# Deferring the layer-1 adaLN modulation of a two-layer hybrid streaming encoder into the first FFN phase

## Chip, cores and metric

One Trainium2 chip, all 8 NeuronCores, one launch. The batch is split over the cores and every core runs the same program on its own sequences; nothing is exchanged. The metric is the device time of the slowest core, in microseconds (us). The engines are called as in the profile: PE (TensorE matmul), PEld (its weight loads), DVE (VectorE), ACT (ScalarE), POOL (GpSimd), SP (SyncE, here only a queue for DMAs). Each runs its own instructions in program order and waits on semaphores.

## What is computed

Two layers run over each sequence. Each begins its two halves with a modulated norm, and the six modulation vectors of a layer come from one matrix product of the condition `c` with `w_ada`:

```python
mod = (jax.nn.silu(c) @ w_ada + b_ada)[:, None, :]
sh1, sc1, g1, sh2, sc2, g2 = jnp.split(mod, 6, axis=-1)
h = rms_norm(x, norm_mix) * (1 + sc1) + sh1
...
x = x + g1 * mix
h = rms_norm(x, norm_ffn) * (1 + sc2) + sh2
up, ffn_new = causal_dwconv(h @ w_up, ffn_prev, conv_ffn_w, conv_ffn_b)
u, gt = jnp.split(up, 2, axis=-1)
x = x + g2 * ((jax.nn.silu(gt) * u) @ w_down)
```

D_MODEL is 1024, so `w_ada` is 1024 x 6144 float32 in each layer (25.2 MB), and D_FF is 2816. A core has six sequences (two prompts of 2048 tokens, four samples of 16 tokens), so `c` has six columns there. Between the two norms stands a mixer (Mamba-2 heads and sliding-window attention) with its in- and out-projections.

## The kernel before

**Order of the work.** The program is recorded operation by operation by a small helper class: `P.op` and `P.dma` append to the stream of one engine, and semaphore waits follow from which resource was last written or read. So each engine executes in exactly the order in which the Python code runs. All matmuls are recorded by the helper on L208, all `tensor_scalar` on L237 or L240, all DMAs on L110. DMAs that load weights are issued by POOL, since they cast float32 to bfloat16 on the way; such a DMA waits at POOL until its buffer is free, and POOL's later DMAs wait behind it. (The profile gives the sizes of DMAs as they are written, in bfloat16: a "1024 KB" load of `wada` reads 2 MB.)

**Prologue.** Constants, the small vectors `VEC`, `silu(c)` as `CSB` (128 x 8 x 6, bfloat16), then eight loads of `WIN` (the input projection of layer 0). The modulation then runs for both layers (L443 and on): for each layer 12 pieces of 512 columns are loaded alternately into two buffers, WAB0 and WAB1, which lie in `UNI`; for each of the 4 blocks of 128 columns of a piece, 8 matmuls (K in 8 steps, 6 columns wide) accumulate in a PSUM bank, and one `tensor_scalar` adds the bias and writes `MOD[:, l, cc, :]`. A layer ends with 16 `tensor_scalar` that fold the norm's weight into the two scale vectors. `MOD` is one resource for both layers.

**Passes.** After that come four passes: each loads 1024 tokens (two tiles of 512; the last pass also has the samples) into `XT`, runs layer 0 and then layer 1 over them, and stores them. A layer of a pass is: norm of tile 0, mixer of tile 0 with its out-projection (`wout_phase`), the same for tile 1, the second norm of each tile (`norm_stages` with kA=4), and `ffn`. A norm's last stage, `st3`, makes 8 times one `scalar_tensor_tensor` on DVE into one of three rotating buffers `TMPF` (512 float32 per partition) and one ACT from it into `HTB`, the modulated activations.

**FFN.** `ffn(l, tiles, prefetch)` has two halves; each has 11 up steps (22 values of `f` in all), then a down phase with 8 pieces. In up step `f`:

- POOL: `load_wu(l, f + 2)` into `WU[(f + 2) % 3]`, which is the buffer that step `f - 1` read last; then, in the first eight steps, one load of `WIN` for the next layer (`prefetch.pop(0)()`).
- DVE: 6 `tensor_scalar` that build the diagonal matrices of the convolution (`DG`, in `UN2`), then the halo columns.
- PE: for each of the two tiles 16 matmuls (`HTB` with `WU`, 8 for u and 8 for g), followed by the 6 convolution matmuls of the tile before (`part2`, kept in `pending`). That is 44 matmuls of 512 columns per step.

`ffn` doesn't use `TMPF`. The PSUM banks alternate: the first tile's are B_D0, B_D1, B_GS, B_SM, the second's B_Y, B_ST, B_T1, B_T2.

Of the kernel before, what the change touches and what calls it, by code (L numbers as in the profile page):

```python
# [7 lines left out]
BF16 = mybir.dt.bfloat16  # L8
# [161 lines left out]
def build():  # L170
# [29 lines left out]
    with contextlib.ExitStack() as st:  # L200
# [13 lines left out]
        def ACT(out, in_, func, reads, writes, scale=1.0, bias=0.0, accum=None):  # L214
            if accum is None:
                P.op("act", lambda e: e.activation(out=out, in_=in_, func=func, bias=bias, scale=scale),  # L216
                     reads, writes)
            else:
                P.op("act", lambda e: e.activation(out=out, in_=in_, func=func, bias=bias, scale=scale,
                                                   accum_out=accum), reads, writes)  # L220
# [100 lines left out]
        MOD = sb("MOD", [128, 2, 48, 6]); CS = sb("CS", [128, 8, 6]); CSB = sb("CSB", [128, 8, 6], BF16)  # L321

        R = {}
        for n in ("WIN GSB SQN PT1 MIX XS QN KN32 V32 LT PT CONVO CFH "
                  "DTR DTA DT ADT ACS NACS WDEC DTW DECF EACS DECSEL SSQ CONST VEC TVB MOD CS CSB").split():
            R[n] = P.res(n)
        for l in range(2):
# [14 lines left out]
        R_AT = [P.res("AT_%d" % i) for i in range(6)]  # L342
        R_CFFO = [P.res("CFFO%d" % i) for i in range(6)]
        R_WAB = [P.res("WAB0"), P.res("WAB1")]
        R_XDT = [P.res("XDT%d" % i) for i in range(2)]
        R_XW = [P.res("XW%d" % i) for i in range(2)]
        R_XD = [P.res("XD%d" % i) for i in range(2)]
# [8 lines left out]
        def fence():  # L356
            MSET("dve", FEN[:, 0:1], 0.0, ALIASED)
# [75 lines left out]
        P.tag = "mod"  # L433
        WAB = [UNI[:, 0:4096].rearrange("p (k n) -> p k n", k=8), UNI[:, 4096:8192].rearrange("p (k n) -> p k n", k=8)]
        pi = 0
        for l in range(2):
            for piece in range(12):
                buf = pi % 2
                P.dma("pool", WAB[buf], wada_d[l, :, :, piece * 512:(piece + 1) * 512], (), [R_WAB[buf]])
                for cq in range(4):  # L440
                    cc = piece * 4 + cq
                    bank = B_D0 if cc % 2 == 0 else B_D1
                    for k in range(8):  # L443
                        MM(BK[bank][:, 0:6], WAB[buf][:, k, cq * 128:(cq + 1) * 128], CSB[:, k, :],
                           k == 0, k == 7, [R_WAB[buf], R["CSB"]], [BKr[bank]])
                    TS(MOD[:, l, cc, :], BK[bank][:, 0:6], VEC[:, l, 16 + cc:17 + cc], None, ALU.add, None,
                       [BKr[bank], R["VEC"]], [R["MOD"]])
                pi += 1
            for kind, nb in ((1, 0), (4, 8)):
                for k in range(8):  # L450
                    cc = kind * 8 + k
                    TS(MOD[:, l, cc, :], MOD[:, l, cc, :], 1.0, VEC[:, l, nb + k:nb + k + 1], ALU.add, ALU.mult,
                       [R["MOD"], R["VEC"]], [R["MOD"]])

        def load_wo(l, d):
            P.dma("pool", WO[d % 3][:], wout_d[l, :, d, :].rearrange("p (m c) -> p m c", m=8), (), [R_WO[d % 3]])

        def build_dgx(l):
            for c in range(6):
# [11 lines left out]
        def norm_stages(l, t, kA, kS):  # L471
            NT = t.NT
            cs = slice(t.c0, t.c0 + NT)
            s = t.seq
            tg = ("S:" if t.sample else "P:") + ("norm%d" % (1 if kA == 1 else 2))
            NB = B_ST

            def st1():
                old = P.tag; P.tag = tg
                for k in range(8):  # L480
                    ACT(SQN[:, k, :NT], XT[:, k, cs], AF.Square, [R_X[t.idx][k]], [R["SQN"]])
                P.tag = old

            def st2():
                old = P.tag; P.tag = tg
                for k in range(8):
                    MM(BK[NB][:, :NT], ONESB[:], SQN[:, k, :NT], k == 0, k == 7, [R["SQN"], R["CONST"]], [BKr[NB]])
                ACT(BK[NB][:, :NT], BK[NB][:, :NT], AF.Ln, [BKr[NB]], [BKr[NB]], scale=1.0 / 1024, bias=EPS)
                ACT(BK[NB][:, :NT], BK[NB][:, :NT], AF.Exp, [BKr[NB]], [BKr[NB]], scale=-0.5)
                P.tag = old  # L490

            def st3():
                old = P.tag; P.tag = tg
                for k in range(8):
                    tb, tr = tmpf()
                    STT(tb[:, :NT], BK[NB][:, :NT], MOD[:, l, kA * 8 + k, s:s + 1], XT[:, k, cs], ALU.mult, ALU.mult,
                        [BKr[NB], R["MOD"], R_X[t.idx][k]], [tr])
                    ACT(HTB[:, k, cs], tb[:, :NT], AF.Identity, [tr, R["MOD"]], [R_H[t.idx]],
                        bias=MOD[:, l, kS * 8 + k, s:s + 1])
                P.tag = old  # L500
            return [st1, st2, st3]
# [360 lines left out]
        def wout_phase(l, tl, nstages=None):  # L862
            P.tag = ("S:" if tl[0].sample else "P:") + "wout"
            wtag = P.tag
            c_lo = tl[0].c0
            ncol = sum(t_.NT for t_ in tl)
            for d in range(8):
                wo, wor = WO[d % 3], R_WO[d % 3]
                bank = B_D0 if d % 2 == 0 else B_D1
                for m in range(8):  # L870
                    MM(BK[bank][:, :ncol], wo[:, m, :], MIX[:, m, :ncol], m == 0, m == 7, [wor, R["MIX"]], [BKr[bank]])
                if d + 3 < 8:
                    load_wo(l, d + 3)
                if nstages is not None and d in (0, 2, 4):
                    nstages[d // 2]()
                    P.tag = wtag
                for t_ in tl:
                    o0 = t_.c0 - c_lo
                    cs_ = slice(t_.c0, t_.c0 + t_.NT)
                    STT(XT[:, d, cs_], BK[bank][:, o0:o0 + t_.NT], MOD[:, l, 2 * 8 + d, t_.seq:t_.seq + 1], XT[:, d, cs_],  # L880
                        ALU.mult, ALU.add, [BKr[bank], R["MOD"], R_X[t_.idx][d]], [R_X[t_.idx][d]])

        def load_wu(l, f):
            P.dma("pool", WU[f % 3][:], wup_d[l, :, f], (), [R_WU[f % 3]])
# [5 lines left out]
        JT.joint = True; JT.sample = True; JT.NT = 64; JT.c0 = 1024; JT.slot = 2 * 514; JT.idx = 2  # L890
        JT.first = True; JT.last = True; JT.seq = -1

        def ffn(l, tiles_all, prefetch):
            fence()
            pending = []
            tiles = [t_ for t_ in tiles_all if not t_.sample]
            stl = [t_ for t_ in tiles_all if t_.sample]
# [6 lines left out]
            for hf in range(2):  # L904
                P.tag = "ffn_up"
                for fi in range(11):
# [2 lines left out]
                        load_wu(l, f + 2)  # L909
                    if prefetch:  # L910
                        prefetch.pop(0)()
                    wu, wur = WU[f % 3], R_WU[f % 3]
                    dg, dgr = DG[f % 2], R_DG[f % 2]
                    for ug in range(2):
# [85 lines left out]
                for (d, t) in order:  # L1000
                    piece = (hf, d)
                    if piece != prev_piece:
                        wd_step[0] += 1
                        nxt_i = wd_step[0] + 1
                        if nxt_i < len(wd_seq):
                            hf_n, d_n = wd_seq[nxt_i]
                            P.dma("pool", WD[nxt_i % 2][:], wdn_d[l, :, hf_n, d_n], (), [R_WD[nxt_i % 2]])
                        prev_piece = piece
                    n = wd_step[0]
                    wd, wdr = WD[n % 2], R_WD[n % 2]  # L1010
                    NT = t.NT
                    cs = slice(t.c0, t.c0 + NT)
                    bank = it % 8
                    it += 1
                    for fi in range(11):
                        MM(BK[bank][:, :NT], wd[:, fi, :], ACTT[:, fi, cs], fi == 0, fi == 10,
                           [wdr, R_AT[t.idx]], [BKr[bank]])
                    if getattr(t, "joint", False):
                        for t_ in stl:
                            cs_ = slice(t_.c0, t_.c0 + 16)  # L1020
                            o0 = t_.c0 - 1024
                            STT(XT[:, d, cs_], BK[bank][:, o0:o0 + 16], MOD[:, l, 5 * 8 + d, t_.seq:t_.seq + 1], XT[:, d, cs_],
                                ALU.mult, ALU.add, [BKr[bank], R["MOD"], R_X[t_.idx][d]], [R_X[t_.idx][d]])
                        continue
                    STT(XT[:, d, cs], BK[bank][:, :NT], MOD[:, l, 5 * 8 + d, t.seq:t.seq + 1], XT[:, d, cs],
                        ALU.mult, ALU.add, [BKr[bank], R["MOD"], R_X[t.idx][d]], [R_X[t.idx][d]])
            while prefetch:
                prefetch.pop(0)()
            for t in tiles_all:
                if t.last:  # L1030
                    rr = R_CFFO[2] if t.sample else R_CFFO[t.idx]
                    P.dma("sp", cf_o[l, t.seq], CFFO[t.idx].rearrange("p f u k -> p (f u k)"), [rr], [RO])

        for pi_, tiles in enumerate(passes):
# [8 lines left out]
            for l in range(2):  # L1043
# [37 lines left out]
                pf = []  # L1081
                if nxt < 8:
                    pf = [(lambda k=k, ln=nxt % 2: load_win_piece(ln, k)) for k in range(8)]
                ffn(l, tiles, pf)
            for t in tiles:
                P.dma("sp", yT_d[:, :, c0d + t.c0:c0d + t.c0 + t.NT].rearrange("c p t -> p c t"),
                      XT[:, :, t.c0:t.c0 + t.NT], [R_X[t.idx][k] for k in range(8)], [RO])
# [106 lines left out]
```

How the kernel before makes its waits and increments, by code:

```python
        def run(engh, lst):  # L131
            for waits, fn, inc, tag in lst:
                for k, v in waits:
                    engh.wait_ge(sems[k], v)
                if fn is not None:
                    ins = fn(engh)
                    ins.then_inc(sems[inc[0]], inc[1])
                    if TAGS:
                        try:
                            self.tagmap[ins.ins.name] = (tag, [k for k, v in waits])
                        except Exception:
                            pass
```

## Time and profile before

| | us |
|---|---|
| median of 2 runs | 5596.94 (5591.06 to 5602.83) |
| profiled execution | 5590.34 |
| its span, core 1 (the slowest) | 5588.8 |
| spans of the 8 cores | 5542.8 to 5588.8 |
| mean granted TensorE clock | 0.891 to 0.895 of full speed |
| busy on core 1: PE / PEld / DVE / ACT / POOL | 4203.4 / 2159.8 / 2050.4 / 2261.1 / 454.1 |

The profile is one execution on the chip. Its page sums a core's instructions by engine and by group, follows the chain of waits that ended last, and gives the DMA traffic; the trace behind it can be asked for stretches of time. A DMA's row on POOL shows its issue alone; when its data had landed is given as "us to landing". A row of a timeline merges neighbouring instructions of one kind: start, time, engine, line, operation, written and read tiles, shape, count, and in brackets the idle time of the engine before it and what ended it.

### The profile page before, as it was taken

How to read it: one execution, taken by the hardware profiler on the slowest of the kernel's cores; microseconds unless marked ns; L12 is line 12 of the kernel's file. 1: busy time of each engine (PE TensorE's matmuls, PEld its weight loads, DVE VectorE, ACT ScalarE, POOL GpSimd, SP SyncE). 2: the span in 40 equal slices, each digit the busy share in tenths (PEclk: the TensorE clock that was granted, in tenths of full speed). 3: DMA queues.
4: the chain of work that ended last, by engine and by line, in shares of the span. 5: the costliest groups of instructions: out<-in, count | busy, mean ns of one | idle time of the engine just before them, and what ended most of it. 6: DMA issues, size and time to landing. Idle time of an engine off the chain costs nothing.

```text
span 5588.8 us, 82413 instructions; the slowest of 8 cores (5542.8 to 5588.8 us)
## 1 busy us (share of the span) xinstructions
PE 4203.4 (75%) x27016; PEld 2159.8 (39%) x27016; DVE 2050.4 (37%) x5610; ACT 2261.1 (40%) x4609; POOL 454.1 (8%) x735
## 2 busy tenths in 40 slices
PE   0177997789677987799578987797774599774698
PEld 0144444434244444344244444443442344442343
DVE  1144333433243334433343334332444344444343
ACT  0065335632264235522464236422554323654422
POOL 1100000000001000000000000100000000010000
PEclk9988998899889998899789998998885699895799
DMA  8901431143312431153214321245011243010233
GB/s 131 132 11 24 77 52 25 16 84 55 92 17 42 74 57 17 19 85 51 79 16 74 59 38 16 49 73 111 12 18 16 51 68 59 12 24 11 34 56 71
DMA packets 144819, 280.85 MB, mean 50 GB/s; under 512 B 33552, under 2 KB 62096, under 8 KB 144400
## 3 DMA queue, kind: packets, MB, share of 16 engines
q0 software_dynamic: 108432, 235.79, 27.1%
q1 hardware_dynamic: 35968, 39.79, 2.2%
q8 instruction: 224, 3.67, 0.3%
q14 instruction: 195, 1.60, 0.1%
HBM read 491.37 MB, written 20.84 MB: 92 GB/s over the span
## 4 chain that ended last, share of the span: by engine, by line
PE 62%; DMA 11%; DVE 11%; ACT 8%; issue 6%; POOL 1%; DVEq 0%; ACTq 0%; POOLq 0%; SPq 0%
PE bk L208 61%; DMA WD<-wdn 3%; DVE TMPF L232 3%; DMA UNI<-wada 3%; DVE UN L229 2%; ACT UN L216 2%; DMA WO<-wout 2%; DVE TMPF L229 1%; POOL TMPF L813 1%; ACT TMPF L216 1%; DVE DGX L237 1%; DMA yT<-XT 1%; PE bk L212 1%; DMA WIN<-win 1%; ACT SQN L216 1%
## 5 line engine op out<-in xcount | busy, mean ns | idle before, releaser
L208 PE MATMUL bk<-HTB,WU 128*128 128x512 bf16 (+1 forms) x6336 | 1317.0, 362 | 36.6 <-ACT HTB L216 36.6
L223 ACT CAST UN<-bk 128x512 bf16<-128x512 f32 (+1 forms) x792 | 431.5, 545 | 1253.3 <-PE bk L208 568.5
L208 PEld LDWEIGHTS bk<-HTB,WU 128*128 128x128 bf16 x6336 | 577.5, 98 | 718.0 <-issue 64.2
L208 PE MATMUL bk<-UNI,WD 128*128 128x512 bf16 (+1 forms) x3168 | 636.0, 360 | 66.7 <-DMA WD<-wdn 37.9
L232 DVE SCALAR_TENSOR_TENSOR XT<-bk,MOD,XT 128x512 f32<-128x512 f32 (+1 forms) x576 | 328.9, 577 | 686.2 <-PE bk L208 671.1
L208 PE MATMUL bk<-UN 128*128 128x512 bf16 (+1 forms) x2376 | 527.6, 358 | 4.2 <-ACT UN L223 4.1
L232 DVE SCALAR_TENSOR_TENSOR UNI<-bk,VEC,UN 128x512 bf16<-128x512 f32 (+1 forms) x396 | 276.4, 699 | 590.2 <-PE bk L208 555.5
L208 PEld LDWEIGHTS bk<-UNI,WD 128*128 128x128 bf16 x3168 | 283.3, 98 | 419.3 <-issue 106.4
L216 ACT ACTIVATE SQN<-XT 128x512 bf16<-128x512 f32 (+1 forms) x384 | 188.2, 490 | 542.3 <-DVE XT L232 294.7
L208 PE MATMUL bk<-HTB,WIN 128*128 128x512 bf16 (+1 forms) x2112 | 385.6, 327 | 0.0
L208 PE MATMUL bk<-MIX,WO 128*128 128x512 bf16 (+1 forms) x1152 | 265.0, 387 | 133.4 <-DMA WO<-wout 46.6
L208 PE MATMUL bk<-WIN,HTB 128*128 128x136 bf16 (+3 forms) x1152 | 231.2, 367 | 116.9 <-ACT HTB L216 87.6
L208 PEld LDWEIGHTS bk<-UN 128*128 128x128 bf16 x2376 | 215.9, 97 | 257.0 <-issue 7.2
L232 DVE SCALAR_TENSOR_TENSOR TMPF<-bk,MOD,XT 128x512 f32<-128x512 f32 (+1 forms) x384 | 221.9, 578 | 238.8 <-ACT bk L216 184.8
L237 DVE TENSOR_SCALAR UN<-IDB,VEC 128x128 bf16<-128x128 bf16 x1056 | 266.9, 253 | 99.3 <-DVE UN L237 5.4
L216 ACT ACTIVATE UN<-bk,VEC 128x512 f32<-128x512 f32 (+1 forms) x396 | 257.0, 649 | 113.4 <-PE bk L208 112.7
L216 ACT ACTIVATE HTB<-TMPF,MOD 128x512 bf16<-128x512 f32 (+1 forms) x384 | 224.0, 583 | 96.7 <-DVE TMPF L232 74.3
L208 PEld LDWEIGHTS bk<-HTB,WIN 128*128 128x128 bf16 x2112 | 170.7, 104 | 183.4 <-issue 39.3
L216 ACT ACT_TABLE_LOAD x66 | 84.7, 1283 | 343.0 <-PE bk L208 301.2
L208 PEld LDWEIGHTS bk<-MIX,WO 128*128 128x128 bf16 x1152 | 108.2, 105 | 281.8 <-issue 190.6
L229 DVE TENSOR_TENSOR MIX<-bk,TMPF 64x256 bf16<-64x256 f32 (+1 forms) x272 | 111.6, 410 | 282.5 <-PE bk L208 180.4
L110 POOL DMA_DIRECT2D WU<-wup x176 | 93.3, 531 | 1465.1 <-PE bk L208 1454.7
(167 smaller groups left out, 5209.7 us busy)
## 6 DMA issues: line engine op xcount, KB each, us to landing
WU<-wup POOLq DMA_DIRECT2D x176, 512.0 KB, 5.6
WD<-wdn POOLq DMA_DIRECT2D x128, 352.0 KB, 4.7
WO<-wout POOLq DMA_DIRECT2D x144, 256.0 KB, 4.8
WIN<-win POOLq DMA_DIRECT2D x64, 514.0 KB, 7.7
UNI<-wada POOLq DMA_DIRECT2D x24, 1024.0 KB, 14.2
XT<-xT SPq DMA_DIRECT2D x8, 2048.0 KB, 12.8
yT<-XT SPq DMA_DIRECT2D x8, 2048.0 KB, 7.8
ssmT<-HT SPq DMA_DIRECT2D x12, 128.0 KB, 1.7
```

The source lines that it names most:

```text
L110: return eng.dma_start(out=out, in_=in_)
L208: P.op("pe", lambda e: e.matmul(out, lhsT=lhsT, rhs=rhs, start=start, stop=stop, skip_group_check=skip), reads, writes)
L212: P.op("pe", lambda e: e.transpose(out, in_, ident), reads, writes)
L216: P.op("act", lambda e: e.activation(out=out, in_=in_, func=func, bias=bias, scale=scale), reads, writes)
L223: P.op("act", lambda e: e.copy(out=out, in_=in_), reads, writes)
L229: P.op("dve", lambda e: e.tensor_tensor(out=out, in0=in0, in1=in1, op=op), reads, writes)
L232: P.op("dve", lambda e: e.scalar_tensor_tensor(out=out, in0=in0, scalar=scalar, in1=in1, op0=op0, op1=op1), reads, writes)
L237: P.op(eng, lambda e: e.tensor_scalar(out=out, in0=in0, scalar1=s1, scalar2=None, op0=op0), reads, writes)
L813: P.op("pool", lambda e, a=t1[:QB, :], b_=szb[:QB, :]: e.tensor_tensor(out=a, in0=a, in1=b_, op=ALU.mult), [t1r, szr], [t1r])
```

## The change

The modulation of layer 0 stays in the prologue. That of layer 1 is cut into 48 closures, one for each block of 128 columns, and a 49th for the 16 folding operations. They are given to the first `ffn` of the program (pass 0, layer 0), which runs three of them at the start of each up step `f`, after the loads of `WU` and `WIN` and ahead of everything else of the step: 48 blocks in the steps 0 to 15, and the folding in step 16. A block has a load of its own, 128 columns wide, into one of the three `TMPF` buffers, and all use the bank B_T2. The resource `MOD` is split in two, one for each layer.

```diff
-        for l in range(2):
+        for l in range(1):
             for piece in range(12):
...
+        def mod_deferred(l):
+            cl = []
+            for cc in range(48):
+                def fn(cc=cc):
+                    old_tag = P.tag
+                    P.tag = "mod"
+                    i = cc % 3
+                    stg = TMPF[i][:].bitcast(BF16).rearrange("p (k n) -> p k n", k=8)
+                    P.dma("pool", stg, wada_d[l, :, :, cc * 128:(cc + 1) * 128], (), [R_TMPF[i]])
+                    bank = B_T2
+                    for k in range(8):
+                        MM(BK[bank][:, 0:6], stg[:, k, :], CSB[:, k, :], k == 0, k == 7, [R_TMPF[i], R["CSB"]], [BKr[bank]])
+                    TS(MOD[:, l, cc, :], BK[bank][:, 0:6], VEC[:, l, 16 + cc:17 + cc], None, ALU.add, None,
+                       [BKr[bank], R["VEC"]], [RMOD[l]])
+                    P.tag = old_tag
+                cl.append(fn)
...
+            def fin():
+                for kind, nb in ((1, 0), (4, 8)):
+                    for k in range(8):
+                        cc = kind * 8 + k
+                        TS(MOD[:, l, cc, :], MOD[:, l, cc, :], 1.0, VEC[:, l, nb + k:nb + k + 1], ALU.add, ALU.mult,
+                           [RMOD[l], R["VEC"]], [RMOD[l]])
+            cl.append(fin)
+            return cl
...
-        def ffn(l, tiles_all, prefetch):
+        def ffn(l, tiles_all, prefetch, extra=None):
             fence()
+            extra = extra or []
...
                     if prefetch:
                         prefetch.pop(0)()
+                    for _ in range(3):
+                        if extra:
+                            extra.pop(0)()
                     wu, wur = WU[f % 3], R_WU[f % 3]
...
-                ffn(l, tiles, pf)
+                ffn(l, tiles, pf, mod_deferred(1) if (pi_ == 0 and l == 0) else None)
```

The diff moves instructions on three engines. On POOL, in the up steps 0 to 2 of the first FFN, there stand before (`WU`, `WIN`: weight buffers; `wup`, `win`: the tensors they are loaded from):

```order
L110 DMA WU<-wup 128x2048
L110 DMA WIN<-win 128x2056
L110 DMA WU<-wup 128x2048
L110 DMA WIN<-win 128x2056
L110 DMA WU<-wup 128x2048
L110 DMA WIN<-win 128x2056
```

And after the change, in the up steps 0 and 1 (`wada` is `w_ada`, one row of it a load of 128 columns for each of 8 steps of K):

```order
L110 DMA WU<-wup 128x2048
L110 DMA WIN<-win 128x2056
L110 DMA TMPF<-wada 128x8x128 x3
L110 DMA WU<-wup 128x2048
L110 DMA WIN<-win 128x2056
L110 DMA TMPF<-wada 128x8x128 x3
```

Three loads of `wada` now stand between the `WIN` load of a step and the `WU` load of the next; from step 8 on they follow the `WU` load directly, and in the prologue 12 loads of `wada` are left of 24.

On PE, from the end of up step 0 of the first FFN on, there stand before (`UN` holds the convolution's input and diagonals, `HTB` the activations):

```order
L208 MATMUL bk<-UN 128x512 x6
L208 MATMUL bk<-HTB,WU 128x512 x16
L208 MATMUL bk<-UN 128x512 x6
L208 MATMUL bk<-HTB,WU 128x512 x16
L208 MATMUL bk<-UN 128x512 x6
```

And after the change (`CSB` is silu(c), `TMPF` the staged block of `w_ada`):

```order
L208 MATMUL bk<-UN 128x512 x6
L208 MATMUL bk<-CSB,TMPF 128x6 x24
L208 MATMUL bk<-HTB,WU 128x512 x16
L208 MATMUL bk<-UN 128x512 x6
L208 MATMUL bk<-HTB,WU 128x512 x16
L208 MATMUL bk<-UN 128x512 x6
L208 MATMUL bk<-CSB,TMPF 128x6 x24
```

In each of 16 up steps 24 small matmuls stand ahead of the step's own 44, behind the convolution matmuls of the step before. On DVE, three `tensor_scalar` into `MOD` stand in the same way ahead of the six that build `DG`.

## Rows read from the trace of the kernel before

**Rows 1.** Chain that ended last, 60 to 300 us: start, us, what

```profile
90.91 14.04 DMA UNI<-wada
105.19 0.52 PE bk L208 x15
106.94 0.49 issue
107.43 15.75 DMA UNI<-wada
```

**Rows 2.** Timeline, end of the modulation of layer 0 and of layer 1

```profile
170.82 5.68 DVE L240 TENSOR_SCALAR MOD<-MOD,VEC 128x6 f32<-128x6 f32 x16
...
272.33 5.29 DVE L240 TENSOR_SCALAR MOD<-MOD,VEC 128x6 f32<-128x6 f32 x16
```

**Rows 3.** Windows: us, busy PE, PEld, DVE, ACT, POOL, PEclk, DMA share, GB/s

```profile
83.00:178.00 95.00, 15.31 (x384) 13.25 (x384) 14.80 (x64) 0.00 (x0) 10.48 (x12) 1.00 1.00 132
178.00:278.00 100.00, 18.80 (x392) 14.27 (x392) 14.45 (x65) 2.45 (x3) 11.94 (x16) 1.00 0.96 132
574.50:641.00 66.50, 66.50 (x310) 30.04 (x309) 23.00 (x77) 26.63 (x44) 7.40 (x14) 1.00 0.67 112
```

**Rows 4.** Timeline, POOL and PE around the start of up steps 2 and 3

```profile
583.32 1.46 PE L208 MATMUL bk<-UN 128*128 128x512 bf16 x6
584.09 0.53 POOL L110 DMA_DIRECT2D WU<-wup  x1 [8.48 <-PE bk L208]
584.61 0.54 POOL L110 DMA_DIRECT2D WIN<-win  x1
584.62 3.61 PE L208 MATMUL bk<-HTB,WU 128*128 128x512 bf16 x16
...
593.53 0.53 POOL L110 DMA_DIRECT2D WU<-wup  x1 [8.38 <-PE bk L208]
```

**Rows 5.** DMA issues in 584:593.5: KB each, us from issue to landing

```profile
WIN<-win POOLq DMA_DIRECT2D x1, 514.0 KB, 8.2
WU<-wup POOLq DMA_DIRECT2D x1, 512.0 KB, 5.4
```

**Rows 6.** DMA in 3872.8:3873.4, amid the one load of `CFH`, 176-byte packets

```profile
DMA packets 540, 0.09 MB, mean 158 GB/s; under 512 B 540, under 2 KB 540, under 8 KB 540
```

**Rows 7.** DMA in 100:160, loads of `wada`, 1024-byte packets

```profile
DMA packets 7902, 8.00 MB, mean 133 GB/s; under 512 B 126, under 2 KB 7899, under 8 KB 7899
```

**Rows 8.** Timeline, PE, two blocks' matmuls in the prologue

```profile
270.20 0.56 PE L208 MATMUL bk<-CSB,UNI 128*128 128x6 bf16 x16 [9.38 <-DMA UNI<-wada]
```

**Rows 9.** Timeline, ACT and PE at the first matmuls after the norm

```profile
567.35 0.72 ACT L216 ACTIVATE HTB<-TMPF,MOD 128x512 bf16<-128x512 f32 x1 [0.20 <-DVE FEN L244]
568.22 5.77 PE L208 MATMUL bk<-HTB,WU 128*128 128x512 bf16 x16 [6.09 <-ACT HTB L216]
573.82 1.46 PE L208 MATMUL bk<-UN 128*128 128x512 bf16 x6
```

**Rows 10.** Windows (columns as in rows 3), PE after two idle times

```profile
286.00:290.00 4.00, 3.24 (x29) 3.27 (x30) 0.63 (x3) 1.42 (x4) 0.00 (x0) 0.50 0.02 6
292.00:293.00 1.00, 1.00 (x4) 0.40 (x3) 0.56 (x4) 0.12 (x1) 0.00 (x0) 0.64 0.00 0
...
570.00:571.00 1.00, 1.00 (x4) 0.33 (x3) 0.02 (x1) 0.73 (x2) 0.00 (x0) 0.50 0.00 0
573.00:574.00 1.00, 1.00 (x6) 0.45 (x5) 0.00 (x0) 0.00 (x0) 0.00 (x0) 1.00 0.00 0
```

**Rows 11.** Timeline, POOL and PE at up step 11, behind the down phase

```profile
710.58 0.53 POOL L110 DMA_DIRECT2D WD<-wdn  x1 [6.07 <-PE bk L208]
711.10 0.55 POOL L110 DMA_DIRECT2D WU<-wup  x1
714.62 7.07 PE L208 MATMUL bk<-HTB,WU 128*128 128x512 bf16 x32
```

**Rows 12.** DMA issues in 710:715: KB each, us from issue to landing

```profile
WU<-wup POOLq DMA_DIRECT2D x1, 512.0 KB, 6.6
WD<-wdn POOLq DMA_DIRECT2D x1, 352.0 KB, 4.6
```

**Rows 13.** Timeline, PE, between the norm and the first mixer

```profile
286.76 3.79 PE L208 MATMUL bk<-WIN,HTB 128*128 128x136 bf16 x32 [11.49 <-ACT HTB L216]
```

More of the change, by code:

```diff
@@ L323, in build @@
         R = {}
-        for n in ("WIN GSB SQN PT1 MIX XS QN KN32 V32 LT PT CONVO CFH "
+        for n in ("WIN MOD1 GSB SQN PT1 MIX XS QN KN32 V32 LT PT CONVO CFH "
                   "DTR DTA DT ADT ACS NACS WDEC DTW DECF EACS DECSEL SSQ CONST VEC TVB MOD CS CSB").split():
@@ L344, in build @@
         R_WAB = [P.res("WAB0"), P.res("WAB1")]
+        RMOD = [R["MOD"], R["MOD1"]]
         R_XDT = [P.res("XDT%d" % i) for i in range(2)]
@@ L496, in st3 @@
                     STT(tb[:, :NT], BK[NB][:, :NT], MOD[:, l, kA * 8 + k, s:s + 1], XT[:, k, cs], ALU.mult, ALU.mult,
-                        [BKr[NB], R["MOD"], R_X[t.idx][k]], [tr])
-                    ACT(HTB[:, k, cs], tb[:, :NT], AF.Identity, [tr, R["MOD"]], [R_H[t.idx]],
+                        [BKr[NB], RMOD[l], R_X[t.idx][k]], [tr])
+                    ACT(HTB[:, k, cs], tb[:, :NT], AF.Identity, [tr, RMOD[l]], [R_H[t.idx]],
                         bias=MOD[:, l, kS * 8 + k, s:s + 1])
@@ L880, in wout_phase @@
                     STT(XT[:, d, cs_], BK[bank][:, o0:o0 + t_.NT], MOD[:, l, 2 * 8 + d, t_.seq:t_.seq + 1], XT[:, d, cs_],
-                        ALU.mult, ALU.add, [BKr[bank], R["MOD"], R_X[t_.idx][d]], [R_X[t_.idx][d]])
+                        ALU.mult, ALU.add, [BKr[bank], RMOD[l], R_X[t_.idx][d]], [R_X[t_.idx][d]])
         def load_wu(l, f):
@@ L1022, in ffn @@
                             STT(XT[:, d, cs_], BK[bank][:, o0:o0 + 16], MOD[:, l, 5 * 8 + d, t_.seq:t_.seq + 1], XT[:, d, cs_],
-                                ALU.mult, ALU.add, [BKr[bank], R["MOD"], R_X[t_.idx][d]], [R_X[t_.idx][d]])
+                                ALU.mult, ALU.add, [BKr[bank], RMOD[l], R_X[t_.idx][d]], [R_X[t_.idx][d]])
                         continue
                     STT(XT[:, d, cs], BK[bank][:, :NT], MOD[:, l, 5 * 8 + d, t.seq:t.seq + 1], XT[:, d, cs],
-                        ALU.mult, ALU.add, [BKr[bank], R["MOD"], R_X[t.idx][d]], [R_X[t.idx][d]])
+                        ALU.mult, ALU.add, [BKr[bank], RMOD[l], R_X[t.idx][d]], [R_X[t.idx][d]])
             while prefetch:
                 prefetch.pop(0)()
+            while extra:
+                extra.pop(0)()
             for t in tiles_all:
```

## The prediction

> **What bounds the kernel now.** I read the chain of waits first. In the prologue it shows one pattern, a dozen microseconds or more of "DMA UNI<-wada" and then half a microsecond of matmuls, twelve times over for 24 pieces, as two are in flight [rows 1]. The windows say the same in totals: in either layer's stretch PE is busy for 15 to 19 us of 95 to 100, the DMA engines for 96 to 100%, at 132 GB/s [rows 3]. So the prologue is a stream of loads and nothing else. The two ends of a layer's modulation are on DVE: layer 0 is folded at 170.82 + 5.68 = 176.50 us, layer 1 at 272.33 + 5.29 = 277.62 us [rows 2]. The first mixer follows only then; its first matmuls start at 286.76 [rows 13].
>
> Then the place to which the work goes, the up steps of the first FFN. There the windows show the opposite: PE busy for 66.50 of 66.50 us at full clock (1.00, 2.4 GHz), the DMA engines for 67% [rows 3]. An up step lasts 593.53 - 584.09 = 9.4 us, from one issue of a `WU` load to the next [rows 4]. Here every wait of PE is time.
>
> **The removed part.** Twelve loads, 384 small matmuls and 64 DVE operations leave the prologue. What followed the second folding now follows the first, with the same norm behind it: 277.62 - 176.50 = **101.1 us saved**. That is 1.8% of the time, and also the most that the change can give: even if the moved work cost nothing, the result would be within 2%, about what a measurement of this kernel can tell from no change.
>
> **The added part: when can a block's data be there?** The three loads of step f stand on POOL behind the `WU` load of that step, which needs the buffer that step f-1 reads. In the trace this load goes out at 584.09, and PE enters the step at 584.62 [rows 4]; it is the release of the buffer by the last up matmul of step f-1 that frees POOL. PE now meets, at the entry of the step, 24 matmuls that read the three blocks. So POOL can issue the three loads only about when PE asks for them. The three `TMPF` buffers are free much earlier, right after step f-1's small matmuls, but the order on POOL makes no use of that. Step f's loads are never earlier than 0.5 us before PE needs them, and PE stands through their whole way, behind the big loads that were issued first.
>
> *Landing.* From the issue of `WU`, the `WIN` load has landed at 0.5 + 8.2 = 8.7 us, `WU` alone at 5.4 us [rows 4, 5]. So 512 KB behind other traffic cost 8.7 - 5.4 = 3.3 us, and a lone load has 5.4 - 3.3 = 2.1 us that don't depend on size.
>
> *Price of a block.* No row shows a load of this form: 256 KB written in 1024 pieces of 256 bytes, read in pieces of 512. Nearest below it are the 176-byte packets of `CFH`: 540 in 0.6 us, so 1024 in 1.1 us if their number counts, or 262 KB at 158 GB/s = 1.7 us if bytes count [rows 6]. Above it are the prologue's packets of 1024 bytes: 7902 in 60 us, so 1024 of them in 7.8 us, but their bytes pass at 133 GB/s, which makes 2.0 us for 262 KB [rows 7]. Both byte rates lie close together though the packets differ by a factor of six, so I go by bytes, at the rate of the same tensor with all cores loading, and add a tenth for the shorter pieces: **2.2 us a block, 6.6 us for three**. Ends kept for the range: 1.1 and 7.8 us.
>
> The Trainium skill ("DMA: Bandwidth & Descriptors", section "Anatomy of one DMA") fits such a load as 2.0 us plus its bytes at 436 GB/s. Its fixed part agrees with the 2.1 us above; its rate does not, since rows 6 and 7 show 158 and 133. By its rate three blocks would take 1.8 us.
>
> *Behind the landing.* The last block's 8 matmuls and the wake-up take about 0.5 us (16 took 0.56 us [rows 8]); the first two blocks' matmuls run while the third travels. The entry without the change was 0.5 us behind the issue of `WU`, which takes the same amount off.
>
> *The clock.* After an idle 6.09 us the first 16 matmuls took 5.77 us instead of 3.61 [rows 9, 4], with the granted clock at 0.50 (1.2 GHz) and back at 1.00 only at 573 [rows 10]: 2.2 us lost. After 11.49 us idle [rows 13] the clock stayed at 0.50 from 286 until within 292 to 293 [rows 10], some 5.9 us, so 2.9 us lost. PE will idle about 11 to 15 us in each step and busy itself for 9.4: I take **2.4 us** a step, with 0 and 2.9 as ends.
>
> **The sum by steps.**
> - Steps 1 to 7, with a `WIN` load: 8.7 + 6.6 + 0.5 - 0.5 + 2.4 = 17.7 us each, 7 times: 123.9.
> - Steps 8 to 15 without it, except 11: 5.4 + 6.6 + 0.5 - 0.5 + 2.4 = 14.4 each, 7 times: 100.8.
> - Step 11 comes out of the down phase: `WU` is issued at 711.10 and lands 6.6 us later, PE entered at 714.62 [rows 11, 12]. The blocks are there at 711.1 + 6.6 + 6.6 + 0.5 = 724.8; 10.2 late, with the clock 12.6.
> - Step 0: `WU` and `WIN` have long been issued; the blocks wait for `TMPF`, which the second norm reads until 568.1 [rows 9]. First issue about 567, three blocks at 567 + 2.1 + 6.6 + 0.5 = 576.2. Tile 0's up matmuls, done in the shadow of the norm before, now follow: 5.8 us at the low clock, then 3.5 for tile 1: 585.5, against 573.8: 11.7.
> - Step 16: 16 folding operations, 5.3 us on DVE [rows 2], ahead of the diagonals that PE needs some 8 us into the step: 1.
>
> In all 250.0 us. Hidden and priced at nothing: the 48 `tensor_scalar` (0.2 us each, beside PE's up matmuls), the later `WU`, `WIN` and `WD` loads, which have more time than before, and the change of resource. The 384 matmuls are in the waits. The bank B_T2 is free at the entry of a step, since the `part2` that uses it comes after the step's first tile.
>
> Net: 250.0 - 101.1 = +148.9. Against the profiled execution (5590.3 us, of which 5588.8 is the span): **5739 us, +2.7%**. The median of the runs before lies 6.6 us above that execution; the same difference on it would give 5746.
>
> **Rivals.**
>
> 1. *The loads hide (not slower).* If POOL got the blocks out in the step before, three blocks and two big loads would be 6.6 + 2 x 3.3 = 13.2 us of traffic against 9.4 of PE for steps 1 to 7, some 4 us of wait, and none later; with 24 small matmuls (three times 0.3 us) everywhere: 8 x 4 + 16 x 0.9 = 46, so 5535 us, within 2%. For it: the DMA engines idle for a third of these steps [rows 3]. Against it: the order on POOL, shown above. The kernel isn't slower as long as the wait per step is below 101.1 / 16 = 6.3 us.
> 2. *Cheap blocks (within 2%).* At 1.1 us a block, 48 x 1.1 = 53 us less: 5686 us. For it: short packets at the highest rate seen [rows 6]. Against: `wada` itself never went above 133 GB/s as a mean [rows 7]. The rate of the Trainium skill named above would give 48 x 1.6 = 77 us less: 5662 us. A clock that stays full would take off another 36.
> 3. *Dear blocks (slower by far).* If each of the 1024 pieces costs as much as one of the prologue's [rows 7], a block takes 7.8 us: 48 x 5.6 = 269 us more, 6008 us; half way, at 4 us a block, 5825 us. For it: the pieces are a quarter as long, and their number is unchanged. Against: the 176-byte packets pass seven times as fast. The same page of the Trainium skill ("Specifications") puts the least transfer for full rate at 512 bytes, with a read-modify-write below; the written pieces are half of that. `CFH`'s are shorter still, and no slowing is seen there.
> 4. *The prologue keeps its length* because the remaining loads are what fills it: excluded by two stretches of equal length at equal rate [rows 3].
>
> **Chances.** The serial wait as priced 0.68; loads hidden 0.08; cheap blocks 0.14; dear blocks 0.10. The predicted time is the first case's. Its own spread is some 35 us to either side (0.4 us in a block is 19 us, 1 us of clock in a step is 16). The range of 5685 to 5835 us takes in the cheap case's end and the dear case up to 4.2 us a block. Slower by over 2% begins at 5702: nearly all of the first case and the dear one, 0.77. Within 2%: the other two and the first's low tail, 0.22. Faster by over 2% would need more than the prologue gives: 0.01.
>
> **What would show it.** After the change the first mixer's matmuls should start near 185.7 us. In the first FFN, PE should show in 16 steps an idle time "<-DMA TMPF<-wada" in up to three pieces, 11 to 15 us in sum, and a step should last 27 us at first and 24 us from step 8 on, with the granted clock at 0.50 behind each wait. POOL should issue `WU`, `WIN` and three `wada` loads in one burst per step. I am wrong if the blocks land before PE reaches the step (case 1), or if the time from the `WU` load's issue to the third block's landing is far from 15 us (with `WIN`) and 12 us (without).

## The result and the profile after

| | before | after |
|---|---|---|
| median of the runs, us | 5604.89 (10 runs) | 5695.2 (11 runs) |
| profiled execution, us | 5590.3 | 5699.7 |
| mean granted clock on core 1 | 0.892 | 0.879 |

The ratio is **1.0172** (95% interval 1.016 to 1.0184): 96 us slower, where 149 were forecast. It lies inside the stated range of 5685 to 5835 us, but near its lower end (5687 us as the ratio times the profiled execution before, 5699.7 as profiled), and by its sign on the stated side, but short of the 2% that the forecast put the likeliest case beyond. Some executions of every kernel here are disturbed on one die or on both, whose cores then show a lower granted clock; the ratios leave them out, the medians in the table do not. Beside the ratios I use the *die median* of a kernel: take the median span of a die's four cores in each execution, and of these values the median of those within 0.5% of the lowest. It is 5673.3 us for the changed kernel and 5564 to 5571 for the kernel before, by the group of runs.

The page of the changed kernel, part 6, shows the loads in their new form beside those that are left of [rows 3]'s stream (KB each, median us to landing):

```profile
UNI<-wada POOLq DMA_DIRECT2D x12, 1024.0 KB, 13.5
TMPF<-wada POOLq DMA_DIRECT2D x48, 256.0 KB, 7.6
```

The timeline at the end of the prologue answers to [rows 2, 13] (start, us, engine, operation, idle before it and what ended it):

```profile
175.11 5.29 DVE L240 TENSOR_SCALAR MOD<-MOD,VEC 128x6 f32<-128x6 f32 x16
...
189.05 1.18 PE L208 MATMUL bk<-WIN,HTB 128*128 128x136 bf16 x9 [11.16 <-ACT HTB L216]
```

The first mixer starts at 189.05 instead of 286.76, 97.7 us earlier; 101.1 were forecast. Now an up step without a `WIN` load, step 8, POOL and PE, to be laid beside [rows 4]:

```profile
662.18 0.55 POOL L110 DMA_DIRECT2D WU<-wup  x1 [20.19 <-PE bk L208]
662.80 2.61 POOL L110 DMA_DIRECT2D TMPF<-wada  x3
669.38 0.35 PE L208 MATMUL bk<-CSB,TMPF 128*128 128x6 bf16 x8 [6.48 <-DMA TMPF<-wada]
670.82 0.35 PE L208 MATMUL bk<-CSB,TMPF 128*128 128x6 bf16 x8 [1.08 <-DMA TMPF<-wada]
672.26 0.35 PE L208 MATMUL bk<-CSB,TMPF 128*128 128x6 bf16 x8 [1.09 <-DMA TMPF<-wada]
672.48 5.31 PE L208 MATMUL bk<-HTB,WU 128*128 128x512 bf16 x16
...
678.92 3.62 PE L208 MATMUL bk<-HTB,WU 128*128 128x512 bf16 x16
...
683.11 0.55 POOL L110 DMA_DIRECT2D WU<-wup  x1 [17.70 <-PE bk L208]
```

Everything that the forecast named is there: POOL sends the burst only when PE arrives, PE waits three times for a block, and the first up matmuls behind the wait take 5.31 us instead of 3.61. The step lasts 683.11 - 662.18 = 20.9 us instead of 9.5. A step with `WIN`, step 6, PE alone:

```profile
623.92 0.36 PE L208 MATMUL bk<-CSB,TMPF 128*128 128x6 bf16 x8 [8.88 <-DMA TMPF<-wada]
625.36 0.35 PE L208 MATMUL bk<-CSB,TMPF 128*128 128x6 bf16 x8 [1.09 <-DMA TMPF<-wada]
626.88 0.35 PE L208 MATMUL bk<-CSB,TMPF 128*128 128x6 bf16 x8 [1.17 <-DMA TMPF<-wada]
627.10 5.81 PE L208 MATMUL bk<-HTB,WU 128*128 128x512 bf16 x16
```

The waits of the first FFN's stretch, summed (us, times, longest):

```profile
PE bk L208 <- DMA TMPF<-wada: 163.1, 48, 13.1
```

The windows around step 8's wait (us; busy PE, PEld, DVE, ACT, POOL; PEclk, DMA share, GB/s) show the clock at 0.50 (1.2 GHz) behind it, and at 1.00 (2.4 GHz) from about 676:

```profile
661.00:672.40 11.40, 2.75 (x31) 1.44 (x30) 1.36 (x4) 1.27 (x2) 3.17 (x4) 0.71 1.00 115
672.40:674.00 1.60, 1.60 (x12) 0.64 (x10) 0.90 (x5) 0.00 (x0) 0.00 (x0) 0.50 0.00 0
674.00:676.00 2.00, 2.00 (x6) 0.76 (x5) 0.77 (x4) 0.00 (x0) 0.00 (x0) 0.51 0.05 12
676.00:678.00 2.00, 2.00 (x11) 0.87 (x9) 0.00 (x0) 0.71 (x2) 0.00 (x0) 1.00 0.00 0
```

### The profile page after: what moved, and what is told of

Same layout as the page of the kernel before. It is cut to its first block, busy times and chain, and to the rows that moved or that the text cites. A ratio compares the mean times of both kernels' runs of the same rounds, so it can differ in the third digit from the quotient of the medians.

```text
span 5698.1 us, 82491 instructions; the slowest of 8 cores (5651.9 to 5698.1 us)
## 1 busy us (share of the span) xinstructions
PE 4229.9 (74%) x27016; PEld 2160.9 (38%) x27016; DVE 2048.2 (36%) x5610; ACT 2261.9 (40%) x4609; POOL 486.0 (9%) x771
## 4 chain that ended last, share of the span: by engine, by line
PE 60%; DMA 12%; DVE 10%; ACT 8%; issue 7%; POOL 2%; DVEq 0%; ACTq 0%; POOLq 0%; SPq 0%
PE bk L208 59%; DMA WD<-wdn 4%; DVE TMPF L232 3%; DMA TMPF<-wada 2%; DVE UN L229 2%; ACT UN L216 2%; DMA UNI<-wada 2%; DMA WO<-wout 2%; DVE TMPF L229 1%; POOL TMPF L840 1%; ACT TMPF L216 1%; DVE DGX L237 1%; DMA yT<-XT 1%; PE bk L212 1%; DMA WIN<-win 1%
## 5 line engine op out<-in xcount | busy, mean ns | idle before, releaser
L208 PE MATMUL bk<-HTB,WU 128*128 128x512 bf16 (+1 forms) x6336 | 1344.7, 367 | 30.8 <-ACT HTB L216 30.8
L208 PEld LDWEIGHTS bk<-UNI,WD 128*128 128x128 bf16 x3168 | 282.9, 98 | 422.2 <-issue 108.2
L208 PEld LDWEIGHTS bk<-UN 128*128 128x128 bf16 x2376 | 215.8, 97 | 259.5 <-issue 10.1
L208 PE MATMUL bk<-UNI,KT 128*128 128x256 bf16 (+2 forms) x528 | 134.5, 287 | 102.4 <-DVE TMPF L229 57.0
```

The lines of the kernel that those rows point to most:

```text
L208: P.op("pe", lambda e: e.matmul(out, lhsT=lhsT, rhs=rhs, start=start, stop=stop, skip_group_check=skip), reads, writes)
```

## The experiments

### The saving alone

The 49 closures aren't run; `MOD` of layer 1 is set to a constant, so the layer-1 modulation is left out.

```diff
-                ffn(l, tiles, pf, mod_deferred(1) if (pi_ == 0 and l == 0) else None)
+                ffn(l, tiles, pf, None)
+        MSET("dve", MOD[:, 1, :, :], 0.5, [RMOD[1]])
```

> The layer-1 modulation is left out altogether (MOD of layer 1 is set to 0.5), so this is the saving alone. The profile of the changed kernel puts its first mixer matmul 97.7 us earlier (189.05 against 286.76), not 101.1. Theory A (the whole loss lies in the 16 up steps of the first FFN): about 98 us below the kernel before, ratio 0.9825. Theory B (some of the loss lies elsewhere, as in later phases that run differently once all work is shifted): a smaller saving, 60 to 90 us.

Its profiled execution took 5490.0 us against 5590.3: 100 us saved, 1.8% (the median spans of the two dies' cores fell by 97 and 102 us; the die median is 5472.5 us). The saving was no smaller than the shift of the first mixer, so the whole loss is in the added part. From here on that part is taken as 96 + 100 = 196 us (5673.3 - 5472.5 = 201 by die medians).

### The loads alone

The kernel before, with 48 unread loads in the place where the change has them (the modulation itself stays in the prologue).

```diff
+                    if dummy and f < 16:
+                        for cc in range(3 * f, 3 * f + 3):
+                            stg = TMPF[cc % 3][:].bitcast(BF16).rearrange("p (k n) -> p k n", k=8)
+                            P.dma("pool", stg, wada_d[1, :, :, cc * 128:(cc + 1) * 128], (), [R_TMPF[cc % 3]])
```

> The kernel before, with both modulations still in the prologue, and in the first FFN the 48 block loads of the change in the same place of POOL's order, which no matmul reads. Theory A (PE stands because it asks for blocks whose loads go out only when it arrives): the loads alone cost nothing, ratio 1.000 to 1.002. Theory B (the traffic of 48 short-packet loads itself holds up WU, WIN and WD, or POOL is busy issuing them): up to 190 us, ratio up to 1.03.

Measured: 1.003 (1.0016 to 1.0044), 17 us. That is near theory A and slightly above its bound. Core 1's timelines show where they come from. In this kernel each load waits at POOL for the one before it in the same buffer, and `WIN` for the `WIN` before it, so the queue falls behind. POOL in an up step with `WIN`:

```profile
657.71 0.54 POOL L110 DMA_DIRECT2D WIN<-win  x1 [4.42 <-DMA WIN<-win]
659.26 0.89 POOL L110 DMA_DIRECT2D TMPF<-wada  x1 [1.01 <-DMA TMPF<-wada]
661.93 0.88 POOL L110 DMA_DIRECT2D TMPF<-wada  x1 [1.78 <-DMA TMPF<-wada]
663.69 0.87 POOL L110 DMA_DIRECT2D TMPF<-wada  x1 [0.88 <-DMA TMPF<-wada]
664.56 0.55 POOL L110 DMA_DIRECT2D WU<-wup  x1
```

And PE at that time, entering its next step:

```profile
665.69 5.30 PE L208 MATMUL bk<-HTB,WU 128*128 128x512 bf16 x16 [2.29 <-DMA WU<-wup]
```

The `WU` that PE needs, issued at 652.74, is late by 2.29 us, and behind that wait the matmuls take 5.30 us instead of 3.61. There are four such waits, 5.9 us in sum, and at the start of the first down phase one of 10.1 us for `WD`, behind which 44 matmuls take 12.2 us instead of 9.7; with the slower matmuls that is about the 17 us.

Traffic is not the 196 us, but it isn't free: with 154 GB/s moved from 606.8 to 664.6 (111 GB/s in such steps before), loads that nobody reads push back one that PE needs.

### The loads one step earlier

The changed kernel; in each up step the three block loads stand ahead of `load_wu`. PE's order is unchanged.

```diff
+                    now = [extra.pop(0) for _ in range(3) if extra]
+                    for ld_, _fn in now:
+                        ld_()
                     if f + 2 < 22:
                         load_wu(l, f + 2)
                     if prefetch:
                         prefetch.pop(0)()
-                    for _ in range(3):
-                        if extra:
-                            extra.pop(0)()
+                    for _ld, fn_ in now:
+                        fn_()
```

> The changed kernel with one difference: in each up step the three block loads stand ahead of the WU load on POOL, so they go out about one step earlier; PE's order is the same. Theory A: with WIN the third block was ready 14.5 us behind the WU issue and a step lasts 9.5, so 5 us of wait are left in 7 steps and some 1 us in the others, 16 times 1.5 us of small matmuls, perhaps 14 us of clock: about 85 us of cost against 98 saved, so 5580 to 5595, ratio 0.997 (range 0.985 to 1.003). Theory B (traffic or the matmuls themselves): stays near 1.017.

Measured: 0.9998 (0.9981 to 1.0015). A swap of two statements brings back 97 of the 196 us, so the order on POOL is the cause of half the cost, as forecast. But the other half came out as expected for the wrong reason. I had expected 5 us of wait for blocks in seven steps; these waits are nearly gone, 25.8 us in all with 14.5 in one, and yet the steps last over 14 us. In their place stand 34.1 us of waits for DVE:

```profile
PE bk L208 <- DVE MOD L237: 34.1, 28, 3.1
...
PE bk L208 <- DMA TMPF<-wada: 25.8, 6, 14.5
```

The timeline of PE at the entry of one step, and behind it that of the next:

```profile
547.71 0.34 PE L208 MATMUL bk<-CSB,TMPF 128*128 128x6 bf16 x8
549.85 0.34 PE L208 MATMUL bk<-CSB,TMPF 128*128 128x6 bf16 x8 [1.80 <-DVE MOD L237]
550.73 0.34 PE L208 MATMUL bk<-CSB,TMPF 128*128 128x6 bf16 x8 [0.54 <-DVE MOD L237]
550.93 5.30 PE L208 MATMUL bk<-HTB,WU 128*128 128x512 bf16 x16
...
562.12 0.34 PE L208 MATMUL bk<-CSB,TMPF 128*128 128x6 bf16 x8
```

All blocks use one bank, so the second block's matmuls wait for the first one's `tensor_scalar`; and that stands on DVE behind the `scalar_tensor_tensor` of the tile just finished. The chain takes 550.93 - 547.71 = 3.2 us, and the up matmuls behind it 5.30 us instead of 3.61. A step lasts 562.12 - 547.71 = 14.4 us: 4.9 over 9.5, of which 3.2 are the chain and 1.7 the clock.

### The small matmuls alone

To test this third theory: the kernel before, with the change's matmuls and bias operations at the entry of 16 steps, fed from a buffer that is always there, their results going to a scratch tile.

```diff
+                    if dummy and f < 16:
+                        for cc in range(3 * f, 3 * f + 3):
+                            for k in range(8):
+                                MM(BK[B_T2][:, 0:6], WO[cc % 3][:, k, :], CSB[:, k, :], k == 0, k == 7,
+                                   [R_WO[cc % 3], R["CSB"]], [BKr[B_T2]])
+                            TS(DTA[:, 0:6], BK[B_T2][:, 0:6], VEC[:, 1, 16 + cc:17 + cc], None, ALU.add, None,
+                               [BKr[B_T2], R["VEC"]], [R["DTA"]])
```

> The kernel before, plus at the entry of the up steps 0 to 15 of the first FFN the 24 small matmuls and three bias operations of the change, fed from the out-projection buffers, so without any load or wait for one (both modulations stay in the prologue; the three results go to a scratch tile). In the run with the loads first, steps lasted 14.3 us instead of 9.5 though PE waited only 26 us for blocks in all. Theory C (the chain matmuls - bias on DVE - next matmuls in one bank, and the granted clock that falls behind it, cost 4 to 5 us a step): 60 to 80 us more than before, ratio 1.011 to 1.014. Theory A as first put (small matmuls cost 1.5 us a step): 24 us, ratio 1.004.

Measured: 1.0123 (1.008 to 1.0166), 69 us or 4.3 us a step, for matmuls that in themselves take 16 us. The timeline of core 1, DVE and PE, shows the reason for the long first wait:

```profile
588.95 0.75 DVE L232 SCALAR_TENSOR_TENSOR UNI<-bk,VEC,UN 128x512 bf16<-128x512 f32 x1 [1.30 <-ACT UN L216]
589.61 0.22 DVE L237 TENSOR_SCALAR DTA<-bk,VEC 128x6 f32<-128x6 f32 x1
589.98 0.35 PE L208 MATMUL bk<-CSB,WO 128*128 128x6 bf16 x8 [1.80 <-DVE DTA L237]
```

And the windows show the clock, with PE in this step never idle for longer than those 1.80 us:

```profile
587.00:589.00 2.00, 1.17 (x13) 0.60 (x11) 0.23 (x2) 1.06 (x2) 1.05 (x2) 1.00 0.00 0
589.00:591.00 2.00, 0.49 (x14) 0.47 (x15) 1.05 (x3) 0.00 (x0) 0.00 (x0) 0.76 0.60 80
591.00:593.00 2.00, 2.00 (x13) 0.78 (x11) 1.15 (x5) 0.00 (x0) 0.00 (x0) 0.50 1.00 191
```

A handful of tiny matmuls strung on DVE costs the large ones behind them half their rate for some 3 to 6 us: sixteen take 4.9 to 6.6 us instead of 3.6 in most steps. It isn't so every time: in 16 of the 128 cases (16 steps on 8 cores) they took 3.5 to 3.6 us.

### Loads late or early, matmuls together or apart

Two more kernels complete a table of four. In them a step's blocks are taken apart: one at the entry into bank T1, one behind tile 0's up matmuls into GS, one ahead of tile 1's into SM. The one kernel keeps the loads where the change has them, the other has them early.

```diff
+                    rest = list(now)
+                    if rest:
+                        rest.pop(0)[1](B_T1)
...
+                        if ti == 1 and rest:
+                            rest.pop(0)[1](B_SM)
                         for k in range(8):
                             MM(BK[bu][:, :NT], wu[:, k, 0:128], HTB[:, k, cs], k == 0, k == 7, [wur, R_H[t.idx]], [BKr[bu]])
...
+                        if ti == 0 and rest:
+                            rest.pop(0)[1](B_GS)
                         if pending:
                             pending.pop(0)()
```

> The changed kernel with its loads where they are and only the blocks' matmuls moved: one block at a step's entry (bank T1), one behind tile 0's up matmuls (GS), one ahead of tile 1's (SM). With the loads late or early and the matmuls at the entry or apart, this is the third of four cases (late and entry: 1.0172; early and entry: 0.9998). In the changed kernel's trace the third block was ready 2.9 us behind the first. Theory D (late loads hide the chain: what PE waits for at the entry is a landing, now the first block's): 15 steps get back 2.9 us, 43 us, ratio 1.009 to 1.010. Theory E (chain and wait simply add, so the chain's 66 us go away in full): ratio 1.005.

> The fourth case: the block loads ahead of the WU load on POOL and the matmuls apart, still three blocks in each of the steps 0 to 15. The chain and the low clock should be gone; left are 48 times 0.35 us of matmuls, step 0's wait, and in the steps with WIN a DMA queue that needs about 11 us a step (512 + 514 + 786 KB at 160 to 180 GB/s) against 9.9: 30 to 45 us against 100 saved, ratio 0.988 to 0.990. If early loads and apart matmuls don't combine (the queue binds): 0.995 or more.

| ratio; die median, us | together at the entry | apart |
|---|---|---|
| loads late (as in the change) | 1.0172; 5673.3 | 1.010 (of die medians); 5628.4 |
| loads early | 0.9998; 5568.8 | 0.9965 (0.991 to 1.0019); 5520.2 |

The 1.010 is not a ratio of timed runs, but that of the die medians, 5628.4 over 5570.8 us, and so a weaker figure than the others; those of the changed kernel and of the fourth case, taken in this way, are 1.018 and 0.991. By die medians early loads bring 104.5 us with the matmuls together and 108.2 apart, and taking the matmuls apart brings 44.9 us with late loads and 48.6 with early ones: the two add. For late loads theory D had 43 us and theory E 66. On core 5 of the kernel with late loads and matmuls apart PE waits for one block a step, and the clock is still low behind the wait:

```profile
577.41 0.36 PE L208 MATMUL bk<-CSB,TMPF 128*128 128x6 bf16 x8 [9.00 <-DMA TMPF<-wada]
577.63 4.97 PE L208 MATMUL bk<-HTB,WU 128*128 128x512 bf16 x16
582.44 0.34 PE L208 MATMUL bk<-CSB,TMPF 128*128 128x6 bf16 x8
```

With early loads I had forecast 0.988 to 0.990 and missed, narrowly by die medians (0.991); the timed ratio rests on four executions, two at 5542 and 5546 us and two at 5592 and 5596. What is left lies in the steps with `WIN`, which carry 512 + 514 + 768 KB: on core 5 their `WU` loads go out 10 to 16 us apart, 13.6 on average (474.89 to 570.19 for steps 1 to 7) at 138 GB/s, and 10.1 us apart in the two steps behind them. PE's waits for blocks there:

```profile
PE bk L208 <- DMA TMPF<-wada: 32.7, 12, 14.1
```

Whether the traffic itself binds in these steps or the order on POOL, where the second and third load now wait for a buffer that PE frees in mid-step, no run separates.

### The blocks spread over the FFN

The last version takes both lessons and avoids the full steps: loads a step early, one block in each of the steps 2 to 7 (with `WIN`), three in each of the steps 8 to 21, step 11's sent ahead of the down phase's loads, and the folding done with each block. First with the matmuls still at the entry (banks T2 and T1 in turn), then apart.

```diff
+            share = [0, 0] + [1] * 6 + [3] * 14 + [0]
+            take = lambda f_: [extra.pop(0) for _ in range(share[f_]) if extra]
...
+                    if cc // 8 in (1, 4):
+                        nb = 0 if cc // 8 == 1 else 8
+                        TS(MOD[:, l, cc, :], MOD[:, l, cc, :], 1.0, VEC[:, l, nb + cc % 8:nb + cc % 8 + 1], ALU.add, ALU.mult,
+                           [RMOD[l], R["VEC"]], [RMOD[l]])
```

> All loads one step ahead, one block in each of the steps 2 to 7 and three in each of the steps 8 to 21, banks T2 and T1 in turn, the folding done block by block; the blocks' matmuls still at the entry of the step. Waits for blocks should be gone. Theory C: 14 steps still pay the chain and the clock, 3 to 4.5 us each, 6 steps 0.5: about 50 to 65 us against 98 saved, ratio 0.991 to 0.994. Theory A: 14 times 1.5: ratio 0.987.

> As the run before, but the three blocks of a step stand at three places: at the entry (bank T1), behind tile 0's up matmuls (GS), ahead of tile 1's (SM), so that no small matmul waits for DVE and PE's large matmuls stay close together. Theory C: chain and low clock are gone, 48 blocks cost 0.35 to 0.5 us each, some 20 us against 98: ratio 0.986 to 0.987. If the small matmuls cost the same wherever they stand: as the run before.

> The spread version with matmuls apart again, in five rounds, since its interval was wide (0.9756 to 0.9886) and its profiled execution, 5497 us, lay as low as the kernel without any layer-1 modulation (5490). If the deferral is hidden but for its 48 times 0.35 us of matmuls: ratio 0.984 to 0.986.

At the entry: the profiled execution took 5544.9 us against 5590.3, a ratio of 0.992, without an interval (die median 5520.0). Apart: 0.9821 (0.9756 to 0.9886) and, in the second run, **0.9849 (0.9826 to 0.9873)**, the first below the 0.986 expected, the second inside its 0.984 to 0.986. Its first profiled execution took 5497.1 us, 7 us above the kernel without any layer-1 modulation; its die medians, 5473.6 and 5476.6 us, are 1 and 4 us above that kernel's 5472.5. PE in a step with three blocks:

```profile
559.59 0.34 PE L208 MATMUL bk<-CSB,TMPF 128*128 128x6 bf16 x8
559.79 3.61 PE L208 MATMUL bk<-HTB,WU 128*128 128x512 bf16 x16
563.24 0.34 PE L208 MATMUL bk<-CSB,TMPF 128*128 128x6 bf16 x8
563.44 1.46 PE L208 MATMUL bk<-UN 128*128 128x512 bf16 x6
564.74 0.34 PE L208 MATMUL bk<-CSB,TMPF 128*128 128x6 bf16 x8
564.94 3.61 PE L208 MATMUL bk<-HTB,WU 128*128 128x512 bf16 x16
568.39 1.46 PE L208 MATMUL bk<-UN 128*128 128x512 bf16 x6
569.69 0.34 PE L208 MATMUL bk<-CSB,TMPF 128*128 128x6 bf16 x8
```

No wait, no slow matmul: the step lasts 569.69 - 559.59 = 10.1 us. The two versions differ in where the small matmuls stand, in their banks, and in that the loads of the second and third block go out later, when PE has freed their buffers in mid-step; that is together about 48 us by their profiled executions, 46 by die medians. This version beats both kernels.

### The clock alone

To price the clock inside the changed kernel, PE was given matmuls of constants to do while it waits; they go into the bank that the block then overwrites.

```diff
+                    nf = (0 if cc < 3 else (44 if cc < 24 else 26)) if cc % 3 == 0 else (4 if cc > 2 else 0)
+                    for _ in range(nf):
+                        MM(BK[bank][:, 0:512], ONESB[:], MIX[:, 0, :], True, True, [R["CONST"], R["MIX"]], [BKr[bank]])
```

> The changed kernel with matmuls of constants of 512 columns put ahead of the blocks' matmuls on PE, 44 per step with WIN and 26 without, and 4 between blocks, so that PE works while it waits. If the low granted clock after each wait costs what the trace shows (the first 16 matmuls 5.2 to 6.4 us instead of 3.6), 15 steps get back 1.6 to 2.8 us each: 25 to 40 us less than the changed kernel, ratio to the kernel before about 1.011. If the clock term is only an accounting of the same wait, no change: 1.017. If the filler outlasts the waits, slower than 1.017.

> The run with filler matmuls again, with slightly fewer (42 and 22 ahead, 3 between), in five rounds, since the first had too few undisturbed executions. In that run's profile the cores 0 to 3, undisturbed, were each 15 to 20 us shorter than those of the changed kernel. If that is the clock's share in the loss: 0.3 to 0.4% below the changed kernel, ratio to before 1.013 to 1.014. If it was chance: 1.017.

The filler did its work: the clock is at 1.00 through the wait, and the up matmuls behind it are back at 3.61 us in 13 of the 15 steps with a filler (4.6 us in the other two; the row of core 1, then the window of the wait):

```profile
527.74 3.61 PE L208 MATMUL bk<-HTB,WU 128*128 128x512 bf16 x16
```

```profile
513.90:527.70 13.80, 12.16 (x76) 5.66 (x75) 1.20 (x3) 0.69 (x1) 3.06 (x4) 1.00 1.01 133
```

What it brings is small, but it is there. The die median falls from 5673.3 us to 5663.6 in the first run, and to 5652.9 in the second, with slightly fewer filler matmuls (42 and 22 ahead, 3 between); of these 20 us some 5 may be that group of runs, in which the kernel before has 5564 and not 5571. In the profiled executions, the stretch from the first to the twentieth issue of `WU` in this FFN takes 443.8, 446.8, 446.5 and 444.0 us on cores 0 to 3 of the changed kernel, and 428.5, 436.9, 433.7 and 429.5 us in the first run with filler. The lowest timed runs were 5686.9 and 5683.5 us against 5690.2. So the filler gives back 10 to 20 us, less than the 25 to 40 expected and less than the 31 us by which the up matmuls behind the waits are too slow (next section). The filler has waits of its own, "<-DVE MOD" of up to 0.6 us, 30 of them on core 1 and 16.8 us in sum. The clock's share in the 196 us thus lies between these 10 to 20 and 31 us; the rest is waiting.

## Why the prediction was right, and where its sizes were off

*The saving.* Forecast 101.1 us; the first mixer moved by 97.7, and the kernel without the work was 100 us faster. Right. Layer 0's own folding ended at 180.4 us, 3.9 us later than in the trace before.

*When a block can be there.* Right, and shown by the swap on POOL: with PE's order untouched, 97 us went away. The signs named were there, somewhat smaller: 11.1 us of waits in step 6 and 8.7 in step 8 (11 to 15 forecast), steps of 23.9 and 20.9 us (27 and 24), and the third block ready 12.6 and 10.1 us behind the issue of `WU` (15 and 12).

*The sum by steps*, core 1, from the `WU` issues in the trace after and before (step 10's end from the first wait for `WD`'s buffer; step 0 against PE's shift at the entry of the FFN, 556.78 - 463.02 = 93.8 us):

| | forecast | measured |
|---|---|---|
| steps 1 to 7 | 123.9 | 105.0 |
| steps 8 to 15 without 11 | 100.8 | 80.3 |
| step 11 | 12.6 | 10.9 |
| step 0 | 11.7 | 10.0 |
| step 16 | 1 | 2.5 |
| sum | 250.0 | 208.7 |

With the saving this makes 111 for this execution, whose span grew by 109.3 us, and the timed runs say 96. Three terms were mis-sized: a block's price and the clock were too high, the folding too low. The forecast gave 0.77 to a result slower by over 2% and 0.22 to one within 2%; the second came, and the range holds the result by 2 to 15 us only.

*The price of a block*: 2.2 us taken, 1.44 measured, the distance of the three block landings in step 8 (669.38, 670.82, 672.26). That is 262 KB at 182 GB/s, faster than either rate I had leaned on [rows 6, 7]. In 15 steps, three blocks each, that is 34 of the 41 us by which the sum was too high. The bytes of [rows 6], 1.7 us, came nearest and the prologue's packet count, 7.8 us, is excluded, but the packet count of [rows 6], 1.1 us, is hardly farther off. The tenth that I added for short pieces had nothing behind it, and the rate of a stretch of loads without pause was the wrong row for a burst between pauses; why the burst is faster no run here shows. My own rows had a better one: `WU` with `WIN` behind it, 512 KB in 3.3 us, which is 160 GB/s [rows 5].

The Trainium skill ("DMA: Bandwidth & Descriptors", section "Specifications") puts the least transfer for full rate at 512 bytes. In this trace pieces of 256 written bytes (512 read) pass at 182 GB/s, above the 160 of the 4 KB pieces of `WU` and `WIN`, so the case "dear blocks" has nothing for it here.

*The clock*: 2.4 us a step taken, 1.7 in step 8 (5.31 against 3.61), 2.2 in step 6 (5.81 against 3.61), and 1.4 to 2.8 over the steps 1 to 15, 30.9 us in sum or 2.1 a step. That is 5 us of the 41.

*The folding in step 16*: 1 us taken, 2.5 measured: it delays the halo copy and with it the casts by ACT that the next convolution needs.

*The rivals.* "The loads hide" was priced at 5535 us (its sum counts 4 us eight times for seven steps, so 5531). Its mechanism was tried, and gave 0.9998, some 5590: the same 24 small matmuls that I had priced at 0.9 us a step cost 4.3. I counted their busy time and not the waits between them: one bank for all, a DVE operation between any two blocks, and behind other work on DVE. In the changed kernel that error hides, since PE is waiting for landings anyway; it would have spoilt any forecast for a better version. With the chain gone too (loads early, matmuls apart) the die median was 50.6 us below the kernel before, close to the 55 that this rival had. "Cheap blocks" was given 5686 us on the ground of the highest packet rate, and the result, 1.0172 or about 5687 us on the profiled execution's scale, is there, though a block costs 1.44 and not 1.1 us. Of the 53 us that it took off, the blocks' price gave 34 and the clock 5; the rest is the distance between the profiled execution, 5699.7, and what the ratio gives. That its time was hit is in part luck.

## What to carry to other kernels

Work that is moved under a busy engine is hidden only if its data is asked for early. On a queue that issues in order, a load that stands behind one waiting for a buffer goes out when that wait ends, so look at what each load is queued behind, and not at when its own buffer is free. And price tiny operations by their chain, not by their busy time: give each its own bank and put large matmuls between them, or the engine stands, in most steps here its clock fell, and the large matmuls behind paid as well.

## What the runs showed of the hardware that I had not expected

Twenty-four matmuls of 6 columns, with waits of 1.80 and 0.54 us between them, were enough in most steps to bring the granted clock from 1.00 to 0.50 (1.2 GHz), and the 16 large matmuls behind took 5.0 to 6.5 us instead of 3.6. It is not certain: with the blocks spread and at the entry, core 1 had 3.6 us in seven of its 14 steps with three blocks, and 4.9 to 5.3 in the other seven. I had reckoned with the clock only behind idle times of 6 us and more.

In the middle of a burst, pieces of 256 bytes moved faster than the profile's own mean for the same tensor in pieces of 1024: 182 against 133 GB/s [rows 7].
